# Three small modulation operations moved ahead of four convolutions on VectorE

## The diff under test

On VectorE, the copy of the remaining modulation columns from PSUM, the modulated gain of the last norm and the halved residual factor are issued between convolutions 3 and 4 instead of behind convolution 7. No instruction is added or taken out, and no shape changes.

```diff
             for i in range(4):
                 conv(i)
-            for i in range(4, 8):
-                conv(i)
             mod_copy(24, 48, 0, 3)
             dve.wait_ge(S("mod_ready"), 3)
             modulated_gain(2, 32, 0, "norm2")
             link(dve.tensor_scalar(mhalf, modc[:, 16:24, 0], 0.5, None, ALU.mult))
+            for i in range(4, 8):
+                conv(i)
             dve.wait_ge(S("rows_log"), 1)
             link(dve.scalar_tensor_tensor(out=sp, in0=z, scalar=0.0, in1=sp, op0=ALU.max, op1=ALU.add))
             dve.tensor_scalar(r0[64:P, :], sp[64:P, :], SMALLEST_STEP, None, ALU.max).then_inc(S("steps_clipped"), 1)
```

## What the kernel has to compute

```python
mod  = jnp.split(jax.nn.silu(c) @ w_mod[l] + b_mod[l], N_MOD, axis=-1)
modc = jnp.split(jax.nn.silu(c_ctx) @ w_mod[l] + b_mod[l], N_MOD, axis=-1)
h  = modulate(rmsnorm(x, norm1_g[l]), mod[0][:, None], mod[1][:, None])
hc = modulate(rmsnorm(xc, norm1_g[l]), modc[0], modc[1])
u  = jnp.split(h @ w_in[l], split_pts, axis=-1)
uc = jnp.split(hc @ w_in[l], split_pts, axis=-1)
...
qk = jax.nn.silu(dwconv(qk_pre, conv_w, conv_b)).astype(jnp.float32)   # mlstm_prep
q, k = jnp.split(qk, 2, axis=-1)
...
x = x + mod[2][:, None] * gated_merge(y_m, y_a, y_s, u[10], ...)
h2 = modulate(rmsnorm(x, norm2_g[l]), mod[3][:, None], mod[4][:, None])
x = x + mod[5][:, None] * conv_ffn(h2, w_up[l], ffn_conv_w[l], w_down[l])
```

## The kernel as it stood

| | before |
|---|---|
| median of 3 launches | 1278.18 us (1276.17 to 1278.18) |
| profiled launch, its own time | 1276.17 us |
| span of the profiled launch | 1274.3 us |
| mean granted TensorE clock | 0.981 |
| TensorE matmul busy | 1212.5 us (95%) |
| VectorE busy | 836.7 us (66%) |
| ScalarE busy | 631.5 us (50%) |
| GpSimd busy | 534.8 us (42%) |
| share of TensorE in the chain that ended last | 80% |

### One profiled run, no edit

The page is one execution under the profiler, slowest core; times in us unless marked ns, Lnnn a source line. Parts: engine busy times, 40 slices in busy tenths (PEclk is TensorE's granted clock), DMA queues, the critical chain, the costliest instruction groups (busy, mean ns, idle before and its releaser), DMA issues.

```text
span 1274.3 us, 24244 instructions
## 1 busy us (share of the span) xinstructions
PE 1212.5 (95%) x9052; PEld 1134.8 (89%) x9052; DVE 836.7 (66%) x1146; ACT 631.5 (50%) x1008; POOL 534.8 (42%) x283
## 2 busy tenths in 40 slices
PE   6999998998999999999999999987999898999998
PEld 6999998976888999999999888966777798999998
DVE  6887885856864566777555943687646685655555
ACT  5444445625651554444436445565426535655553
POOL 0343456632551524343435645477430483232331
PEclk9999998899999999999989999998999998999999
DMA  8678763433324457787504423222223253555552
GB/s 312 241 260 282 282 215 107 149 123 119 107 100 128 154 200 247 280 279 265 182 33 149 132 95 121 97 73 80 99 83 100 72 177 133 185 181 184 183 186 103
DMA packets 58095, 207.03 MB, mean 162 GB/s; under 512 B 6576, under 2 KB 8240, under 8 KB 57776
## 3 DMA queue, kind: packets, MB, share of 16 engines
q1 hardware_dynamic: 49824, 177.23, 40.6%
q0 software_dynamic: 6912, 25.17, 5.7%
q10 hardware_dynamic: 1296, 3.74, 0.8%
HBM read 205.07 MB, written 1.05 MB: 162 GB/s over the span
## 4 chain that ended last, share of the span: by engine, by line
PE 80%; DVE 8%; issue 4%; ACT 4%; POOL 2%; DMA 1%; DVEq 0%; SPq 0%; POOLq 0%; ACTq 0%
PE psum L609 22%; PE psum L610 21%; PE psum L611 21%; PE psum L949 2%; POOL own_parts L2785 1%; PE psum L620 1%; PE psum L621 1%; PE psum L622 1%; PE psum L743 1%; DMA low<-stream 1%; PE psum L1140 1%; DVE high L2570 1%; DVE parts L2073 1%; PE psum L897 1%; POOL high L2868 1%
## 5 line engine op out<-in xcount | busy, mean ns | idle before, releaser
L609 PE MATMUL psum<-parts 128*128 128x256 f32 x1584 | 452.1, 285 | 16.9 <-DVE parts L2073 10.2
L610 PE MATMUL psum<-parts 128*128 128x256 f32 x1584 | 450.8, 285 | 0.0
L611 PE MATMUL psum<-parts 128*128 128x256 f32 x1584 | 450.6, 284 | 0.0
L609 PEld LDWEIGHTS psum<-parts 128*128 128x128 f32 x1584 | 306.8, 194 | 17.9 <-issue 15.4
L2793 POOL TENSOR_TENSOR parts<-low,parts 128x1024 fp32r<-128x1024 f32 x60 | 157.3, 2622 | 362.2 <-ACT parts L1426 362.2
L610 PEld LDWEIGHTS psum<-parts 128*128 128x128 f32 x1584 | 306.8, 194 | 0.0
L611 PEld LDWEIGHTS psum<-parts 128*128 128x128 f32 x1584 | 306.6, 194 | 0.0
L1426 ACT ACTIVATE parts<-low 128x1024 fp32r<-128x1024 f32 x198 | 207.0, 1055 | 163.6 <-DMA low<-stream 163.0
L2785 POOL TENSOR_TENSOR own_parts<-low,parts 128x1024 fp32r<-128x1024 f32 x76 | 187.3, 2477 | 195.8 <-ACT parts L1495 195.5
L2073 DVE TENSOR_TENSOR parts<-low,parts 128x1024 fp32r<-128x1024 f32 x138 | 173.8, 1284 | 24.5 <-ACT parts L1426 22.9
L611 PE MATMUL psum<-scratch_parts,own_parts 128*128 128x256 f32 (+1 forms) x496 | 149.9, 302 | 0.0
(11 more groups left out here) (355 smaller groups left out, 2178.1 us busy)
## 6 DMA issues: line engine op xcount, KB each, us to landing
low<-stream SPq DMA_DIRECT2D x334, 512.0 KB, 3.5
high<-conditioning POOLq DMA_DIRECT2D x48, 512.0 KB, 5.3
high<-wuq ACTq DMA_DIRECT2D x1, 1152.0 KB, 11.5
low<-x SPq DMA_DIRECT2D x4, 256.0 KB, 6.1
high<-ctx ACTq DMA_DIRECT2D x1, 1024.0 KB, 5.8
out<-low SPq DMA_DIRECT2D x8, 128.0 KB, 1.8
low<-cst ACTq DMA_DIRECT2D x1, 850.5 KB, 5.5
low<-vec ACTq DMA_DIRECT2D x1, 157.5 KB, 6.1
```

The source lines that it names most:

```text
L609: pe.matmul(out, w_hi[:, cols_], x_hi, start=start, stop=False, **kw)
L610: pe.matmul(out, w_hi[:, cols_], x_lo, start=False, stop=False, **kw)
L611: return pe.matmul(out, w_lo[:, cols_], x_hi, start=False, stop=stop, **kw)
```

## A guess before measuring

TensorE sets the end, with the convolutions in its chain: 4.7 us of delay plus about half of a clock drop of up to 1.5 us gives 5.5 us on 1278.18 us, so 1283.7 us, range 1279.2 to 1286.5 us.

## Measured

Run time went up by 0.51%.

The changed kernel takes 1286.42 us (median of 8 launches, 1284.36 to 1289.61) against 1279.61 us before (8 launches): the medians are 6.8 us apart. The ratio is 1.0051, 95% interval 1.0038 to 1.0065, which is 4.9 to 8.3 us more. The profiled launch has a span of 1284.3 us. The totals of the engines don't show where the loss arises: TensorE's busy share is 95% before and after, and its mean granted clock goes from 0.981 to 0.977. It has to be read in the stage of the change.

What follows compares the result with a forecast made beforehand.

Steps and rivals of the forecast that it cites:

- the clock term: TensorE behind its 4.7 us idle stretch: a drop in granted clock adds up to 1.5 us, about half counted.
- That the cost is the wait and not the size: VectorE ahead of convolution 4: gain and halving finish only when a GpSimd subtraction ends, putting 4.7 us on the chain.
- That nothing is won back in the old place: VectorE behind convolution 7: no gain, since it waited 2.98 us for ScalarE's logarithm, which moves back too.
- The named way to the other side: Ahead of convolution 4: both operations find gaps between GpSimd's subtractions, cost 0.17 us each; 0.6 us delay disappears, 1278.5 us.

Runs made afterwards that it cites:

- second launch with the gain alone: Changed kernel with the halving put back behind convolution 7, copy and gain still ahead of convolution 4; second profiled launch: 1283.47 us.
- third launch: Changed kernel with the halving put back behind convolution 7, copy and gain still ahead of convolution 4; third profiled launch: 1285.26 us.

## Afterwards

### Why the prediction was right, and which term was mis-sized

The prediction was 5.5 us more, 1283.7 us in a range of 1279.2 to 1286.5; measured were 6.8 us more, 1286.42 us. Direction and mechanism held; the clock term was too small. Of the 2.7 us between forecast and measured time, about 1.3 us is this term and 1.4 us the base, which was 1278.18 us over the first three launches and 1279.61 us over eight. The measured time lies only 0.08 us inside the range.

**The main cause.** Two VectorE operations of 128x8 elements were put where TensorE waits for VectorE, and each waits there for nearly a whole GpSimd subtraction of 2.34 us: 2.30 and 2.27 us instead of 0.17 us. The convolution right behind them (convolution 4, counted from 0) frees the bank of PSUM, the memory that TensorE writes its products to, which the next query product needs. So TensorE stood idle for 4.86 us and then ran 4.7 us at half its clock. In the trace 4.67 us of waiting and 2.10 us of clock make up 6.77 of the measured 6.8 us. With GpSimd's next subtraction held back until the two were done, and no other work altered, both took 0.17 us and the kernel was back at the time before (ratio 0.9995, 0.9984 to 1.0007).

**That the cost is the wait and not the size: right.** The prediction laid the ends of GpSimd's subtractions beside the ends of the two operations in the old place (696.55 and 698.92 us against 696.57 and 698.94) and read a collision. It placed convolution 4 at 691.9 instead of 687.22 us, 4.7 us later; measured were 4.67 us, counted from the copies ahead of the change. The full size hung on a narrow margin, and that it came out so exactly is in part luck: in the profiled launch of the changed kernel the gain began 0.12 us behind the end of a subtraction, and begun 0.2 us earlier it would have fallen ahead of that end. What the launches that were not profiled paid is not shown; with TensorE's wait filled with products, a second profiled launch with both operations in the new place took 2.29 and 2.33 us.

The Trainium skill, page "SBUF — State Buffer", section "SBUF: two separate sides", says that VectorE and GpSimd share one port pair under an exclusive lock: a GpSimd operation and a VectorE operation that runs in a two-port mode, or that has two inputs in SBUF while the GpSimd operation reads SBUF, exclude each other for the whole instruction, and whichever started first keeps the pair. The traces agree: the gain has two inputs in SBUF, the subtraction reads SBUF, and the gain took 2.30 us, while the copy just ahead of it has one input in PSUM and took 0.17 us. Each side tap of a convolution, which also reads PSUM, took 0.48 us with subtractions running. The halving has a single input; by this rule of the Trainium skill its wait would come from a two-port mode, and no run here separates that from another reason for the same wait.

**That nothing is won back in the old place: right.** There the operations filled time in which VectorE waited for ScalarE's logarithm. After the change that wait grew from 2.98 to 6.10 us, by about the time that the operations had taken there. From the end of the last convolution to the row work behind the logarithm it was 6.18 us before and 6.11 us after: the logarithm had moved back with the convolutions.

**The clock term: mis-sized.** The prediction saw that a short interruption earlier in the stage (0.60 us of idle TensorE) had been followed by 3.4 us at a granted clock of 0.51, put a similar drop at up to 1.5 us and counted about half of it, without saying why half. It came in full and longer: 4.7 us at 0.50, worth 6.77 - 4.67 = 2.10 us. With the idle time filled by 39 unread products, the wait was the same (4.72 us) but the granted clock stayed at 1.00 and the convolution that reads the delayed product (convolution 6) was 4.73 us late instead of 6.77: the clock is worth 2.0 us. The sum with the measured terms, 4.67 + 2.10 us, leaves nothing of the 6.8 us over.

**The named way to the other side** was that the two operations meet gaps between the subtractions and cost about 0.6 us in all (the 1278.5 us given for it does not fit: 0.6 us on 1278.18 us is 1278.8 us). With the subtraction held back this is what happens (0.44 us), and the bare price of 0.17 us each, which the prediction had no row for, is what was measured. It can also happen by luck, at least for one of them: with the gain alone ahead of the convolutions, one profiled launch showed it at 0.21 us, two others at 2.38 and 2.31 us.

### What to carry to other kernels

Before small work is moved on VectorE, look at what GpSimd does at the new place: an operation of 0.17 us can cost as much as the GpSimd instruction beside it, once for each such operation. The operations here that read one input from PSUM, of 0.17 and 0.48 us, did not wait. Where the place cannot be changed, GpSimd's next instruction can be held back until the small work is done: here that left 0.44 us of the 6.8. Work that fills a wait, as these operations did in the old place, is free where it stands, and the same work one queue position ahead of what frees a TensorE bank is paid in full. Add to such a delay the time at half clock that may follow TensorE's idle stretch, 2.0 us here on a wait of 4.7 us.

### What had not been expected of the hardware

The price of one and the same instruction in one kernel varied from 0.21 to 2.38 us between launches, by where it fell against GpSimd's stream: 0.15 us before the end of a subtraction, or 0.04 us behind one.

The halved clock did not come by the length of the idle stretch alone. After 0.60 us of idle TensorE in the kernel before, the clock was at 0.51 for 3.4 us. After 2.56 us of idle TensorE (second launch with the gain alone) the clock fell 0.65 us after work had begun again and stayed at 0.51 for 3.4 us, worth 1.5 us (3.98 against 2.45); after 3.21 us (third launch) it stayed at 1.00 and cost nothing. What decides between the two was not tried.
